# Weight splits in pieces of 256 columns, and two orders of work changed, in a three-block transformer forward pass

## The chip, the cores and the metric

The kernel runs on one core of a Trainium2 chip. Its time is the device time of one launch in microseconds (us). A core has four engines that compute, each with an instruction stream of its own: TensorE (PE in the profile, with PEld for its weight loads), VectorE (DVE), ScalarE (ACT) and GpSimd (POOL). SyncE (SP) issues most of the DMA transfers. The streams are tied together by semaphores alone: an instruction adds to a counter when it is done, and another engine waits for a value of it.

## What is computed

A sequence of 512 positions of width 1024 passes through three blocks in fp32. Each adds an attention or mixing part, a feed-forward part and a gated embedding to the residual h:

```python
def first_block(x, p, positions, ...):
    h = x
    for i in range(2):
        hn = rms_norm(h, attn_norm[i])
        # i == 0: differential attention with a relative bias
        # i == 1: latent attention; its keys and values come from
        #         shared_latent_kv: rms_norm(h, kv_norm) @ w_dkv, ...
        h = h + mix
        h = h + conv_gated_ffn(rms_norm(h, ffn_norm[i]), ffn_w_in[i], ...)
        h = h + per_layer_embedding(h, p[i], ple_norm[i], ple_w_proj[i], ple_w_gate[i])
    return h

def second_block(x, p, ...):
    h = rms_norm_2(x, mix_norm_g)
    z = h @ w_in                      # 23 column tiles of 128
    (nq, kc, vc, ks_, vs_, kw, vw, ng, cu, gq, gk, gv, ga, gr) = jnp.split(z, split_at, axis=-1)
    y_nsa  = nsa_attention(...)       # compressed, selected and window keys
    y_conv = conformer_conv(cu, ...)  # depthwise convolution, layer norm
    o = gla_chunked(gq, gk, gv, log_a)    # gated recurrence: 8 chunks of 64 positions, 4 heads
    y_gla  = rms_norm_2(o, ...) * jax.nn.silu(gr)
    x = x + jnp.concatenate([y_nsa, y_conv, y_gla], axis=-1) @ w_out
    x = x + (silu(norm(x) @ ffn_w_gate) * (norm(x) @ ffn_w_up)) @ ffn_w_down
    x = x + (p @ ple_w_proj) * sigmoid(norm(x) @ ple_w_gate)
    return rms_norm_2(x, final_norm_g)
```

## The kernel before

**Products.** Activations lie transposed in SBUF, features on the partitions and the 512 positions in the free dimension. An output tile is 128 features by 512 positions in PSUM and is summed over 128-row chunks of the input, 8 of them where the input is 1024 wide. To keep fp32 accuracy, weights and activations are each held as a rounded part and its remainder (hi and lo), and a chunk takes three matmuls: hi by hi, hi by lo, lo by hi (L506 to L508 in `tile`, L524 to L526 in `first_tile`, the first tile behind a norm, which takes its inputs chunk by chunk as DVE makes them). So a usual tile is 24 matmuls.

**Weights.** All weights come as one stream of 314 groups through a ring of three slots. For each group SP issues the DMA into `slots` (L452) as soon as the tiles of the group three earlier are done; ACT copies it into `w_hi`, which rounds it (L1863); POOL subtracts to make `w_lo` (L2343), in one instruction for the whole group, and adds to `weights_split`; PE waits for that in `weights()`. Of the groups, 218 have 1024 columns, 48 have 1408 (second feed-forward matrices), 24 have 1280 (`ple`), 16 have 512 (`a_wo`) and 8 have 1536 (`b_pair`).

**Takers.** DVE takes each tile out of one of two PSUM buffers and adds to `tile_taken`; PE may begin tile t when tile t-2 is taken. Between the parts DVE also makes the next input: the gain times h, rounded (`rounding`, L1062), and its remainder (`remainder`, L1068), for 8 chunks. Behind the first block's embedding (`ple0`) two such inputs are made, as block two's attention has two norms' gains on one h: `b_g_hi` and `b_g_lo` along with the last tiles of `ple0`, for the projection `b_dkv` (3 tiles), then `g_hi` and `g_lo` by `gains("attn1")` for `b_dq` (4 tiles). Only then does DVE take the first three tiles of `b_dkv` (`down`, L1156).

**End of the input product of block three.** PE's order there is written out by hand: in the loop over the 23 tiles of `c_in`, small products stand behind certain tiles. Behind tile 19 `compressed_scores(0)`; behind tile 20 `compressed_scores(1)`, `conv_squares()` (L923) and `recurrence_out(0)` (L945, L947: 8 chunks, each three small products); behind tile 21 `recurrence_out(1)` and some more; then tile 22. `recurrence_out(1)` writes the part of the bank `turn` that `recurrence_out(0)` does not, and waits until ACT has made the state sums of the second pair (`gl_sum`).

## Time and profile before

| | us |
|---|---|
| median of 3 runs | 2287.8 |
| lowest and highest | 2279.61, 2292.81 |
| the profiled execution, its time | 2286.76 |
| the profiled execution, its span | 2285.0 |
| mean granted TensorE clock over the span | 0.986 of full |

Times are read from one profiled execution; us in the trace count from the span's start. Busy time is a sum over instructions, so it doesn't tell by itself what an engine cost the kernel: that is in the idle time of the engine that bounds it, and in what ended each idle stretch. An entry like `[2.64 <-POOL w_lo L2343]` says that the engine stood idle for 2.64 us before the instruction, and that the wait ended with POOL's instruction of line 2343. Consecutive matmuls overlap in the trace (0.39 us each, one begun about every 0.23 us), and so do the two halves of a row marked x2 that are merged.

### The profile page before, as it was taken

How to read it: one execution, taken by the hardware profiler on the slowest of the kernel's cores; microseconds unless marked ns; L12 is line 12 of the kernel's file. 1: busy time of each engine (PE TensorE's matmuls, PEld its weight loads, DVE VectorE, ACT ScalarE, POOL GpSimd, SP SyncE). 2: the span in 40 equal slices, each digit the busy share in tenths (PEclk: the TensorE clock that was granted, in tenths of full speed). 3: DMA queues.
4: the chain of work that ended last, by engine and by line, in shares of the span. 5: the costliest groups of instructions: out<-in, count | busy, mean ns of one | idle time of the engine just before them, and what ended most of it. 6: DMA issues, size and time to landing. Idle time of an engine off the chain costs nothing.

```text
span 2285.0 us, 25747 instructions
## 1 busy us (share of the span) xinstructions
PE 2207.8 (97%) x9948; PEld 1719.4 (75%) x9948; DVE 1282.9 (56%) x2189; ACT 930.0 (41%) x1528; POOL 822.2 (36%) x323
## 2 busy tenths in 40 slices
PE   5999999999998999999999999999999999999997
PEld 3777678888886677667888888877774588888885
DVE  5777675554247687783565552286946643333224
ACT  4567443333233466663343332232227632222223
POOL 2232354444443212122444444434320144444442
PEclk8999999999999999999999999999998999999999
DMA  7211233333222211102233332226310033333222
GB/s 255 65 56 56 76 95 100 96 99 107 93 92 77 69 47 33 47 29 83 92 100 95 100 105 97 92 89 194 120 56 19 25 96 94 100 94 109 101 85 83
DMA packets 58793, 200.99 MB, mean 88 GB/s; under 512 B 6608, under 2 KB 10208, under 8 KB 58672
## 3 DMA queue, kind: packets, MB, share of 16 engines
q1 hardware_dynamic: 55808, 194.94, 26.5%
q10 hardware_dynamic: 2864, 4.40, 0.6%
q8 instruction: 80, 1.31, 0.2%
q14 instruction: 41, 0.34, 0.0%
HBM read 197.19 MB, written 7.38 MB: 90 GB/s over the span
## 4 chain that ended last, share of the span: by engine, by line
PE 85%; DVE 8%; ACT 3%; issue 2%; DMA 1%; POOL 0%; SPq 0%; DVEq 0%; ACTq 0%
PE lin L506 23%; PE lin L507 23%; PE lin L508 23%; PE obank L797 2%; PE scores L775 1%; PE turn L606 1%; DVE arena L1084 1%; PE scores L779 1%; PE scores L991 1%; PE scores L639 1%; PE lin L524 1%; DVE arena L1533 1%; PE obank L682 1%; PE lin L525 1%; DVE g_lo L1068 1%
## 5 line engine op out<-in xcount | busy, mean ns | idle before, releaser
L2343 POOL TENSOR_TENSOR w_lo<-slots,w_hi 128x1024 fp32r<-128x1024 f32 (+4 forms) x314 | 815.1, 2598 | 1437.6 <-ACT w_hi L1863 1437.6
L1863 ACT ACTIVATE w_hi<-slots 128x1024 fp32r<-128x1024 f32 (+4 forms) x314 | 349.0, 1111 | 597.2 <-DMA slots<-in_w_ffn_in 276.9
L506 PE MATMUL lin<-g_hi,w_hi 128*128 128x512 f32 x1416 | 557.1, 393 | 0.0
L507 PE MATMUL lin<-g_lo,w_hi 128*128 128x512 f32 x1416 | 551.8, 390 | 0.0
L508 PE MATMUL lin<-g_hi,w_lo 128*128 128x512 f32 x1416 | 551.8, 390 | 0.0
L506 PEld LDWEIGHTS lin<-g_hi,w_hi 128*128 128x128 f32 x1416 | 266.3, 188 | 65.1 <-issue 9.6
L507 PEld LDWEIGHTS lin<-g_lo,w_hi 128*128 128x128 f32 x1416 | 266.4, 188 | 56.9 <-issue 1.9
L508 PEld LDWEIGHTS lin<-g_hi,w_lo 128*128 128x128 f32 x1416 | 266.2, 188 | 55.7
L1136 DVE TENSOR_TENSOR h<-lin,h 128x512 f32<-128x512 f32 x72 | 49.7, 690 | 306.2 <-PE lin L508 297.1
L506 PE MATMUL lin<-f_hi,w_hi 128*128 128x512 f32 x528 | 205.4, 389 | 0.0
L507 PE MATMUL lin<-f_lo,w_hi 128*128 128x512 f32 x528 | 205.4, 389 | 0.0
L508 PE MATMUL lin<-f_hi,w_lo 128*128 128x512 f32 x528 | 205.4, 389 | 0.0
L1928 ACT ACTIVATE arena<-arena,vec 128x512 f32<-128x512 f32 x88 | 71.9, 817 | 129.0 <-DVE arena L1208 128.9
L1883 ACT ACTIVATE arena<-h 128x512 f32<-128x512 f32 x72 | 45.2, 628 | 193.2 <-DVE arena L1084 144.7
L1208 DVE TENSOR_TENSOR arena<-lin,r 128x512 f32<-128x512 f32 x88 | 60.8, 691 | 104.9 <-PE lin L508 104.6
L1211 DVE SCALAR_TENSOR_TENSOR arena<-arena,vec 128x512 f32<-128x512 f32 x88 | 74.0, 841 | 79.1 <-ACT arena L1928 79.1
L506 PEld LDWEIGHTS lin<-f_hi,w_hi 128*128 128x128 f32 x528 | 99.1, 188 | 20.8
L508 PEld LDWEIGHTS lin<-f_hi,w_lo 128*128 128x128 f32 x528 | 99.1, 188 | 20.6
L507 PEld LDWEIGHTS lin<-f_lo,w_hi 128*128 128x128 f32 x528 | 99.1, 188 | 20.4
L506 PE MATMUL lin<-c_mix_hi,w_hi 128*128 128x512 f32 x176 | 73.6, 418 | 2.6 <-POOL w_lo L2343 2.6
L1839 DVE TENSOR_TENSOR arena<-lin,r 128x512 f32<-128x512 f32 x22 | 15.2, 692 | 103.1 <-PE lin L508 103.1
L1214 DVE SCALAR_TENSOR_TENSOR arena<-arena,vec 128x512 f32<-128x512 f32 x88 | 70.2, 798 | 3.1
(427 smaller groups left out, 3508.8 us busy)
## 6 DMA issues: line engine op xcount, KB each, us to landing
slots<-in_w_ffn_in SPq DMA_DIRECT2D x132, 512.0 KB, 3.5
slots<-in_w_ffn_out SPq DMA_DIRECT2D x48, 704.0 KB, 4.0
slots<-in_w_ple SPq DMA_DIRECT2D x24, 640.0 KB, 3.8
slots<-in_w_a_qkv SPq DMA_DIRECT2D x24, 512.0 KB, 3.5
slots<-in_w_c_in SPq DMA_DIRECT2D x23, 512.0 KB, 3.5
slots<-in_w_b_wo SPq DMA_DIRECT2D x16, 512.0 KB, 3.5
slots<-in_w_b_pair SPq DMA_DIRECT2D x8, 768.0 KB, 4.2
slots<-in_w_a_wo SPq DMA_DIRECT2D x16, 256.0 KB, 2.6
```

Of the source, the lines that this page charges most:

```text
L506: pe.matmul(bank[:, parity, :], hi, x_hi, start=k == 0, stop=False)
L507: pe.matmul(bank[:, parity, :], hi, x_lo, start=False, stop=False)
L508: mm = pe.matmul(bank[:, parity, :], lo, x_hi, start=False, stop=k == len(rhs) - 1)
L797: mm = pe.matmul(obank[:, j * P:S], b_v[:, par, x, j * P:(j + 1) * P], b_pts[x][:, j, j * P:S], start=j == 0, stop=j == NQ - 1)
L1136: ve.tensor_tensor(h[:, c, :], lin[:, (t + j) % 2, :], h[:, c, :], ALU.add).then_inc(q.tile_taken, 1)
L1208: ve.tensor_tensor(f_u[:, k, 2:S + 2], lin[:, (t0 + k) % 2, :], r[:, :], ALU.mult)\
L1211: ve.scalar_tensor_tensor(out=f_c[:, k, :], in0=f_u[:, k, 1:S + 1], scalar=vec[:, w + 1:w + 2], in1=f_c[:, k, :], op0=ALU.mult, op1=ALU.ad ...
L1214: ve.scalar_tensor_tensor(out=f_c[:, k, :], in0=f_u[:, k, 0:S], scalar=vec[:, w:w + 1], in1=f_c[:, k, :], op0=ALU.mult, op1=ALU.add).then_ ...
L1863: ac.activation(w_hi[:, slot, at_], slots[:, slot, at_], ACT.Copy).then_inc(q.hi_made, 1)
L1883: ac.activation(dst, h[:, c, :], ACT.Square).then_inc(q.h_squared, 1)
L1928: ac.activation(f_c[:, k, :], f_u[:, k, 2:S + 2], ACT.Identity, bias=vec[:, w + 3:w + 4], scale=vec[:, w + 2:w + 3]).then_inc(q.f_first, 1)
L2343: po.tensor_tensor(w_lo[:, slot, at_], slots[:, slot, at_], w_hi[:, slot, at_].bitcast(F32), ALU.subtract).then_inc(q.weights_split, 1)
```

## The change

Three parts, which do not depend on one another.

1. POOL's split of a weight group is cut into instructions of 256 columns (`PIECE`): 2 for a group of 512, 4 for 1024, 5 for 1280, 6 for 1408 (the last of 128 columns) and 1536. Only the first waits for ACT, and only the last adds to `weights_split`. 314 instructions become 1360.
2. `tile` takes a table of things to issue behind given chunks. `compressed_scores(1)` goes behind chunk 3 of tile 20; the two `recurrence_out` are cut in halves of 4 chunks, of which the first stays behind tile 20, the next two go behind chunks 2 and 5 of tile 21, the last behind tile 21.
3. `gains("attn1")` is cut in two: DVE makes 4 chunks, takes the first tile of `b_dkv`, makes the other 4, and then takes the second and third tile.

```diff
+PIECE = 2 * P
...
-                    if after and k == after[0]:
-                        after[1]()
+                    if after and k in after:
+                        after[k]()
...
-            def recurrence_out(x):
+            def recurrence_out(x, half):
                 pe.wait_ge(q.gl_bd, 4)
                 pe.wait_ge(q.gl_mask, 2)
                 wait(pe, q.gl_sum, 2 * x)
-                for n in range(NCH):
+                for n in range(4 * half, 4 * half + 4):
...
-                mm.then_inc(q.gl_out, 1)
+                if half == 1:
+                    mm.then_inc(q.gl_out, 1)
...
-                    tile(t, t % 2, weights("c_in", j), 0, mix)
+                    between = {20: {3: lambda: compressed_scores(1)},
+                               21: {2: lambda: recurrence_out(0, 1), 5: lambda: recurrence_out(1, 0)}}.get(j)
+                    tile(t, t % 2, weights("c_in", j), 0, mix, after=between)
...
                 if j == 20:
-                    compressed_scores(1)
                     conv_squares()
-                    recurrence_out(0)
+                    recurrence_out(0, 0)
                 if j == 21:
-                    recurrence_out(1)
+                    recurrence_out(1, 1)
...
-            def gains(name):
-
-                for c in range(DC):
+            def gains(name, chunks_):
+
+                for c in chunks_:
                     rounding(g_hi, name, c)
                     remainder(g_hi, g_lo, name, c, rounded[0], q.h_gained)
-                rounded[0] += DC
+                if chunks_[-1] == DC - 1:
+                    rounded[0] += DC
...
-            gains("attn1")
+            gains("attn1", range(0, 4))
...
-            for j in range(3):
+            down(0, 0, "ckv")
+            gains("attn1", range(4, DC))
+            for j in range(1, 3):
                 down(j, j, "ckv")
...
-                po.tensor_tensor(w_lo[:, slot, at_], slots[:, slot, at_], w_hi[:, slot, at_].bitcast(F32),
-                                 ALU.subtract).then_inc(q.weights_split, 1)
+                for x in range(0, at_.stop, PIECE):
+                    some = slice(x, min(x + PIECE, at_.stop))
+                    last = po.tensor_tensor(w_lo[:, slot, some], slots[:, slot, some],
+                                            w_hi[:, slot, some].bitcast(F32), ALU.subtract)
+                last.then_inc(q.weights_split, 1)
```

POOL's stream at its beginning (first row: group 0 to 23, the weights of `a_qkv`), before:

```order
L2343 TENSOR_TENSOR w_lo<-slots,w_hi 128x1024 x24
L2343 TENSOR_TENSOR w_lo<-slots,w_hi 128x512 x16
L2343 TENSOR_TENSOR w_lo<-slots,w_hi 128x1024 x44
L2343 TENSOR_TENSOR w_lo<-slots,w_hi 128x1408 x16
L2343 TENSOR_TENSOR w_lo<-slots,w_hi 128x1280 x8
```

And after, where two rows are one group of 1024 columns:

```order
L2352 ISA
L2352 TENSOR_TENSOR w_lo<-slots,w_hi 128x256 [waits hi_made]
L2352 TENSOR_TENSOR w_lo<-slots,w_hi 128x256 x3
L2352 TENSOR_TENSOR w_lo<-slots,w_hi 128x256 [waits hi_made]
L2352 TENSOR_TENSOR w_lo<-slots,w_hi 128x256 x3
```

The groups keep their order; each has become a run of short instructions with one wait ahead of it.

DVE's stream between `ple0` and `b_dkv` before, from the last chunk of `b_g_lo` on (the L1062 and L1068 rows left out are six more pairs; `arena<-lin,r` is the taking of a `b_dkv` tile):

```order
L1068 SCALAR_TENSOR_TENSOR b_g_lo<-h,vec,b_g_hi 128x512
L1084 TENSOR_TENSOR arena<-arena 128x512
L1062 TENSOR_SCALAR g_hi<-h,vec 128x512
...
L1068 SCALAR_TENSOR_TENSOR g_lo<-h,vec,g_hi 128x512
L1156 TENSOR_TENSOR arena<-lin,r 128x512 x3
L1461 SCALAR_TENSOR_TENSOR arena<-arena,vec 128x512 x2
```

And after:

```order
L1072 SCALAR_TENSOR_TENSOR b_g_lo<-h,vec,b_g_hi 128x512
L1089 TENSOR_TENSOR arena<-arena 128x512
L1066 TENSOR_SCALAR g_hi<-h,vec 128x512
...
L1072 SCALAR_TENSOR_TENSOR g_lo<-h,vec,g_hi 128x512
L1161 TENSOR_TENSOR arena<-lin,r 128x512
L1066 TENSOR_SCALAR g_hi<-h,vec 128x512
...
L1072 SCALAR_TENSOR_TENSOR g_lo<-h,vec,g_hi 128x512
L1161 TENSOR_TENSOR arena<-lin,r 128x512 x2
L1466 SCALAR_TENSOR_TENSOR arena<-arena,vec 128x512 x2
```

The first take has moved ahead of the last four pairs of `g_hi` and `g_lo`; the second and third stay behind all of them.

PE's stream between tile 20 and tile 21 of `c_in` before, from the last matmul of tile 20 to the first of tile 21 (left out are seven more pairs of L945 and L947):

```order
L508 MATMUL lin<-c_mix_hi,w_lo 128x512
L933 MATMUL scores<-arena 128x31 x16
L923 MATMUL stat<-cosb,consts 128x512
L923 MATMUL stat<-sinb,consts 128x512
L945 MATMUL turn<-low,g 128x64
L947 MATMUL turn<-low,g 64x64 x2
...
L506 MATMUL lin<-c_mix_hi,w_hi 128x512
```

And after, from the last matmul of tile 20 into tile 21:

```order
L510 MATMUL lin<-c_mix_hi,w_lo 128x512
L925 MATMUL stat<-cosb,consts 128x512
L925 MATMUL stat<-sinb,consts 128x512
L947 MATMUL turn<-low,g 128x64
L949 MATMUL turn<-low,g 64x64 x2
...
L508 MATMUL lin<-c_mix_hi,w_hi 128x512
L509 MATMUL lin<-c_mix_lo,w_hi 128x512
L510 MATMUL lin<-c_mix_hi,w_lo 128x512
...
L947 MATMUL turn<-low,g 128x64
L949 MATMUL turn<-low,g 64x64 x2
```

The scores are gone from there (they stand in the middle of tile 20 now), and the small products of the recurrence come in runs of 4 pairs with 9 large matmuls between one run and the next, instead of in runs of 8.

## Rows read from the trace of the kernel before

**Rows 1.** The page, busy time of each engine (share of span, instructions).

```profile
PE 2207.8 (97%) x9948; PEld 1719.4 (75%) x9948; DVE 1282.9 (56%) x2189; ACT 930.0 (41%) x1528; POOL 822.2 (36%) x323
```

**Rows 2.** Groups by form, POOL: busy us, mean ns of one, idle before and its releaser.

```profile
L2343 POOL TENSOR_TENSOR w_lo<-slots,w_hi 128x1024 fp32r<-128x1024 f32 x218 | 539.3, 2476 | 954.5 <-ACT w_hi L1863 954.5
L2343 POOL TENSOR_TENSOR w_lo<-slots,w_hi 128x512 fp32r<-128x512 f32 x16 | 21.3, 1331 | 56.4 <-ACT w_hi L1863 56.4
```

**Rows 3.** Timeline, POOL and DVE, before ffn0: start us, us, instruction, idle before.

```profile
293.15 5.65 POOL L2343 TENSOR_TENSOR w_lo<-slots,w_hi 128x1024 fp32r<-128x1024 f32 x2 [2.64 <-ACT w_hi L1863]
293.70 2.84 DVE L1068 SCALAR_TENSOR_TENSOR g_lo<-h,vec,g_hi 128x512 fp32r<-128x512 f32 x1
```

**Rows 4.** Timeline at the end of ple0, DVE and PE.

```profile
675.97 3.40 DVE L1068 SCALAR_TENSOR_TENSOR b_g_lo<-h,vec,b_g_hi 128x512 fp32r<-128x512 f32 x1
713.30 0.47 PE L524 MATMUL lin<-b_g_hi,w_hi 128*128 128x512 f32 x1 [1.77 <-issue]
```

**Rows 5.** Timeline in b_dkv, DVE and PE.

```profile
724.38 2.77 DVE L1068 SCALAR_TENSOR_TENSOR g_lo<-h,vec,g_hi 128x512 fp32r<-128x512 f32 x1
730.62 1.28 DVE L1156 TENSOR_TENSOR arena<-lin,r 128x512 f32<-128x512 f32 x2
731.45 0.77 PE L506 MATMUL lin<-b_g_hi,w_hi 128*128 128x512 f32 x1 [5.57 <-DVE arena L1156]
```

**Rows 6.** Windows, PE: window, us, busy (instructions), granted clock, DMA share, GB/s.

```profile
430.00:440.00 10.00, 10.00 (x46) 1.00 0.26 85
731.20:734.60 3.40, 3.15 (x8) 0.51 0.00 0
789.20:792.60 3.40, 3.35 (x6) 0.50 0.39 159
1692.70:1700.50 7.80, 7.80 (x77) 1.00 0.26 67
1700.50:1707.40 6.90, 6.90 (x23) 0.51 0.01 2
1714.20:1721.00 6.80, 6.80 (x22) 0.50 0.27 77
```

**Rows 7.** Timeline in and near block two's attention, DVE and PE.

```profile
785.45 3.74 DVE L1533 SCALAR_TENSOR_TENSOR arena<-arena,vec 128x512 f32<-128x512 f32 x1
789.25 1.22 PE L811 MATMUL obank<-arena,consts 128*128 128x512 f32 x1 [2.06 <-DVE arena L1533]
819.41 0.50 PE L612 MATMUL stat<-p_in_hi,ones_r 128*128 128x512 f32 x1 [1.52 <-DVE b_sq_lo L1545]
850.61 0.67 PE L811 MATMUL obank<-arena,consts 128*128 128x512 f32 x1 [0.40 <-DVE arena L1540]
1021.41 0.47 PE L506 MATMUL lin<-b_o_hi,w_hi 128*128 128x512 f32 x1 [1.72 <-DVE b_o_lo L1116]
```

**Rows 8.** Timeline at three more places where PE stands idle.

```profile
46.03 1.83 DVE L1394 TENSOR_TENSOR a_sq_lo<-arena,a_sq_hi 128x512 fp32r<-128x512 f32 x1 [6.45 <-ACT arena L1998]
111.76 0.92 PE L639 MATMUL scores<-arena 64*128 64x384 f32 x4 [1.00 <-DVE small L1358]
1543.40 0.47 PE L524 MATMUL lin<-c_mix_hi,w_hi 128*128 128x512 f32 x1 [1.58 <-issue]
```

**Rows 9.** Timeline where POOL's split is the last thing or nearly so.

```profile
296.05 0.50 PE L524 MATMUL lin<-g_hi,w_hi 128*128 128x512 f32 x1 [2.46 <-POOL w_lo L2343]
305.06 5.21 POOL L2343 TENSOR_TENSOR w_lo<-slots,w_hi 128x1024 fp32r<-128x1024 f32 x2 [6.26 <-ACT w_hi L1863]
1578.38 4.88 DVE L1604 TENSOR_TENSOR g<-arena,vec 64x248 f32<-64x248 f32 x2
1580.38 0.50 PE L506 MATMUL lin<-c_mix_hi,w_hi 128*128 128x512 f32 x1 [2.64 <-POOL w_lo L2343]
```

**Rows 10.** Timeline in the steady part of ffn0_in, POOL and DVE.

```profile
421.49 2.40 POOL L2343 TENSOR_TENSOR w_lo<-slots,w_hi 128x1024 fp32r<-128x1024 f32 x1 [2.83 <-ACT w_hi L1863]
427.81 0.69 DVE L1208 TENSOR_TENSOR arena<-lin,r 128x512 f32<-128x512 f32 x1 [0.53 <-PE lin L508]
```

More of the change, by code:

```diff
@@ L627, in lin_ @@
                         tile(TILE["a_qkv"] + 3 * s + j, (TILE["a_qkv"] + 3 * par + j) % 2, w, 0, gs,
-                             after=(1, lambda: norm_sums("attn0")) if s == 0 and j == 1 else None)
+                             after={1: lambda: norm_sums("attn0")} if s == 0 and j == 1 else None)
                 def score(k):
```

## The prediction, made before the changed kernel ran

> **What bounds the kernel now.** I read the busy times first. The reader is to see that TensorE is busy 97% of the span and no other engine above 56% [rows 1]; POOL, which the first part makes busier, stands at 36%. So the change can pay only where PE stands idle or runs at a lower clock, and can cost only where PE already waits for POOL or would begin to. Next I read PE's timeline for idle time and what ended it, then the granted clock in windows, and last, at each place, what DVE and POOL did just before.
>
> The pattern to see is that DVE's and POOL's instructions stretch each other. L1068, which reads two tensors in SBUF, takes 0.75 us when nothing is beside it; beside a split it took 2.84 us [rows 3], 3.40 us [rows 4] and 2.77 us [rows 5]. A two-tensor instruction in the attention of block two took 3.74 us [rows 7]. In each case the DVE instruction began shortly after a split and ended with it. Some of these stand on PE's path.
>
> **Part 1, the pieces: price.** The mean split takes 2.476 us for 1024 columns and 1.331 us for 512 [rows 2]. The difference, 1.145 us for 512 columns, is 0.57 us for 256, and 1.331 - 1.145 = 0.19 us is fixed. So a piece is an estimated 0.76 us, and four are 3.04 us where one was 2.48; with the undisturbed 2.40 us [rows 10] four are about 2.9 us. A group of 1024 gets 0.5 us longer. The 1046 added instructions make POOL 1046 x 0.19 = about 200 us busier, 45% of the span, still with much idle time. That price holds if an instruction of 256 columns has the same fixed part; no such instruction is in the trace, so I bound it by nothing (pieces overlap, as the two halves of a row x2 do) and by twice 0.19.
>
> **Part 1, what it gives.** DVE need no longer wait for the rest of a split of 2.4 us but only for the rest of a piece, up to 0.76 us. Where the wait stood on PE's path, PE gets it back:
> - Start: DVE's L1394 took 1.83 us, ahead of PE's first long wait in attention [rows 8]; at its usual length about 0.8 us less. Three steps of block one's attention with waits like 111.76 [rows 8], 0.4 us each: 1.2.
> - From `ple0` to `b_dkv`: idle 1.77 us [rows 4], behind the stretched 675.97 and others like it. The same place before block three: 1.58 [rows 8]; I take 1.6.
> - Block two's attention: 2.06 us at 789.25 with a stretched L1533 just ahead; 1.52 at 819.41; 0.40 at 850.61 and the like in four further steps, 2.0 together; 1.72 at 1021.41, of which 1.0 [rows 7]. Behind 789.25 the clock fell to 0.50 of full for 3.40 us [rows 6]; at full clock half of that, 1.7, would do. I take 1.5.
>
> Sum without the `ple0` place: 0.8 + 1.2 + 1.6 + 2.06 + 1.5 + 1.5 + 2.0 + 1.0 = 11.6 us. The cover that a shorter DVE wait might fall behind is the split itself, which now ends later; that is the next item.
>
> **Part 1, what it takes.** DVE's instruction now goes between two pieces, and the split pays. That matters where the split ends last, or nearly.
> - First tile of ffn0 at 296.05: idle 2.46 us, ended by POOL [rows 9]. The split took 2.84 us of the 5.65 for two [rows 3]. In pieces it is 2.9 plus one or two DVE instructions between, about 1.0: 3.9, so +1.1.
> - `c_in` at 1580.38: idle 2.64 us, ended by POOL, beside two DVE instructions stretched to 4.88 us in sum [rows 9]. +0.4 and three more DVE instructions of about 0.57 between the pieces: +2.1.
> - The third group of ffn0: its split is the first of the two at 305.06 [rows 9], so it ends near 307.3, some 0.24 us before PE's tile. 0.5 for the pieces plus two DVE instructions of 0.75, less the 0.24: +1.65 (I round up 1.76 less some overlap). The same in block two's feed-forward: 3.3 together. In block three's two places of that sort DVE has less to do: +0.3.
> - The short groups of `a_wo`, whose splits end close to the tile: +0.7.
>
> Sum: 1.1 + 2.1 + 3.3 + 0.3 + 0.7 = 7.5 us. In the steady part of a feed-forward nothing is lost: the split begins at 421.49 and its tile is wanted at about 427.2, just ahead of the take of the tile before it at 427.81 [rows 10], so it may last 5.7 us against 2.9 for four pieces plus some DVE instructions between. SP and its DMAs are not moved: they wait for tiles, not for splits.
>
> **Part 3, the earlier take.** PE stood idle for 5.57 us at 731.45, until DVE took the first tile of `b_dkv`, behind all 8 pairs of `g_hi` and `g_lo` [rows 5]. After the change the take stands behind 4 pairs. A pair is 1.19 us (0.48 + 0.75, a little overlapped), so from 719.1, where the pairs begin, it comes at about 723.9, and tile 1 ends on PE only at about 725.9: the wait is gone. What is late next: the other 4 pairs end at about 723.9 + 0.6 + 4.8 = 729.3, and the second take, which the first tile of `b_dq` waits for, at about 730; PE wants it at 725.9 + 5.5 = 731.4. So 1.4 us are left over, unless a stretched L1068 (2.77 us, 2 us too long [rows 5]) falls into the second half, which the pieces prevent. Queued behind the early take on DVE are the last four pairs, which nobody wants before 731. Behind the wait the clock fell to 0.51 for 3.4 us [rows 6]: 8 matmuls that take 1.8 us at full clock. Without the idle time I expect no fall, and take 1.4 for it. Parts 1 and 3 here: 1.77 + 5.57 + 1.4 = 8.7 us.
>
> **Part 2, the halves.** PE's work is the same; only its order changes. What can be won is the clock. Between tiles 20 and 21 PE ran small products: 77 matmuls from 1692.7 to 1700.5 at full clock; then the granted clock fell to 0.51 for 6.9 us, most of tile 21, and again to 0.50 from 1714.2 to 1721.0, behind the small products after tile 21 [rows 6]. At full clock these 13.7 us would be about 6.9 shorter. Both falls came behind 5 to 9 us of nothing but small products. After the change no run of them is longer than about 3 us, with 9 large matmuls (2 us) between the runs. Against this: the share of small products in the whole stretch is what it was, and part of them now stands inside tiles. A fall could come later, or be one where there were two. There are three more entries into and out of small products, at some 0.1 us each. Bounds: -7.5 (neither falls, and the stretch closes up) and 0. I take -5, nearer to no fall, since a 10 us stretch with a few breaks elsewhere holds the full clock (430 to 440 [rows 6]). The new wait: the first half of `recurrence_out(1)` inside tile 21 needs ACT's state sums, two short ACT instructions behind the first product's end. Queued behind it on PE are the last two chunks of tile 21. With three chunks (2.0 us) between, I cost it at nothing; were that cover gone, it would be under 1 us.
>
> **The sum.** Against the profiled execution's own 2286.76 us (span 2285.0 and 1.8 around it): -11.6 - 8.7 + 7.5 - 5.0 = -17.8, so 2269.0. The median of the three runs is 1.0 above the profiled one, so the forecast is 2270 us.
>
> **Rule against row.** What decides part 1 is whether the two engines change over between two instructions of POOL that follow each other without a wait. The row shows it: of the two splits at 293.15 that lasted 5.65 us in sum, with no wait between, the L1068 that began at 293.70 ended at 296.54, in the middle of the pair [rows 3], not at its end, 298.80. The Trainium skill, "SBUF — State Buffer", section "SBUF: two separate sides", calls the shared ports an exclusive lock that the first one holds for its whole instruction; by that rule too, the trace agrees. But "GPSIMD Engine Reference", section "2.1 Instruction dispatch", in the Trainium skill says that each of its cores begins the next instruction as soon as its own share is done, and nothing brings the cores together between consecutive ones. By that the ports might never be free between short pieces.
>
> **The rivals.**
> - *The clock still falls in `c_in`.* For it: the same small products in the same 30 us. Against: the runs are cut to a third. Part 2 gives 0: -12.8, 2275 us.
> - *A piece costs more, or DVE gets less.* With twice the fixed part a group of 1024 is 1.2 us longer, not 0.5, and more places lose: 12 instead of 7.5, while part 1 wins 7 of its 11.6. -7 - 8.7 + 12 - 5 = -8.7: 2279 us. For it: no piece this short is in the trace.
> - *Pieces hold the ports like one instruction.* Part 1 wins nothing and lengthens splits (+3, as no DVE instruction goes between), part 3 gives 7.0, part 2 gives 5: -9, 2279 us. Against it: the changeover at 296.54 [rows 3].
> - *Better.* No clock fall, and the splits that are late start no later than now: -7.5 in part 2 and losses near 2: about -26, 2261 us.
> - *Slower.* In the feed-forwards' first products (132 tiles) the split outlasts its cover. Four pieces are 2.9 us, and with a DVE instruction of 0.75 behind each, 5.9 against the 5.7 allowed [rows 10]. It decides from 17.8 / 132 = 0.13 us a tile; at 0.3 a tile it is +40 - 18, so 2309 us. Against it: DVE has only some three instructions a tile that meet a split.
>
> **How the numbers follow.** Forecast (2265 to 2274) 44%; clock still falls 19%; dearer pieces 13%; ports not released 7%; better 9%; slower 8%. The range from 2259 to 2283 takes in all cases but the last, and leaves out their outer ends too. A difference within 0.5% (11.4 us) is about what a measurement of this kernel can't tell from no change. Faster by more, below 2276.4: 43 of the forecast's 44, 12 of the clock's 19 and the 9: 64%. Slower: 8%. Within: the rest, 28%.
>
> **What would show it.** Pieces of about 0.73 to 0.76 us on POOL and L1068, L1533 never above about 1.6 us; in place of idle 2.06 at 789.25 and 1.77 at 713.30 less than 0.5; the waits for POOL at the first tile of ffn0 and in `c_in` longer by 1 and 2 us; no wait of 5.57 us in `b_dkv` and full clock behind it; full clock in tiles 21 and 22 of `c_in`. The prediction is wrong if DVE's instructions still stretch to over 2 us beside a run of pieces, or if PE waits for POOL in the steady part of a feed-forward.

## The result: a third of the gain that was forecast

| | median us | lowest and highest | executions |
|---|---|---|---|
| before | 2287.2 | 2277.95, 2294.14 | 20 |
| changed | 2280.7 | 2277.54, 2282.88 | 20 |

The ratio is 0.9978, with a 95% interval from 0.9967 to 0.9988: 5 us faster by the ratio, 6.5 by the medians, where 17.8 were forecast. The profiled execution has a span of 2279.8 us against 2285.0, so the traces can be compared for the same 5 us. The mean granted clock is 0.986 in both.

First the page of the changed kernel, busy time of each engine, against [rows 1]:

```profile
PE 2205.3 (97%) x9948; PEld 1719.2 (75%) x9948; DVE 1228.8 (54%) x2189; ACT 932.0 (41%) x1528; POOL 1053.4 (46%) x1369
```

POOL is 231 us busier (about 200 were forecast) and DVE 54 us less, since it is blocked for less time. Both engines did what part 1 was to make them do. The groups by form on POOL, against [rows 2]:

```profile
L2352 POOL TENSOR_TENSOR w_lo<-slots,w_hi 128x256 fp32r<-128x256 f32 x1312 | 1020.7, 810 | 1201.9 <-ACT w_hi L1870 1201.8
L2352 POOL TENSOR_TENSOR w_lo<-slots,w_hi 128x128 fp32r<-128x128 f32 x48 | 27.8, 579 | 0.0
```

A piece takes 0.81 us on the mean, with DVE's instructions going between; 0.76 was estimated. The median piece took 0.74 us. On DVE three remainders, against the 2.77 us of [rows 5]; the first stands just ahead of the pieces that begin at 725.92, the other two beside them:

```profile
724.18 0.75 DVE L1072 SCALAR_TENSOR_TENSOR g_lo<-h,vec,g_hi 128x512 fp32r<-128x512 f32 x1
725.96 1.25 DVE L1072 SCALAR_TENSOR_TENSOR g_lo<-h,vec,g_hi 128x512 fp32r<-128x512 f32 x1
728.12 1.09 DVE L1072 SCALAR_TENSOR_TENSOR g_lo<-h,vec,g_hi 128x512 fp32r<-128x512 f32 x1
```

An instruction of 0.75 us alone now waits for the rest of one piece at most, 0.3 to 0.5 us here, and the longest L1072 in the whole trace is 1.25 us. The ports change hands between two pieces that follow each other without a wait. That is what the lock of the Trainium skill's "SBUF — State Buffer" (section "SBUF: two separate sides") predicts: by that rule, the trace agrees, and the rival built on the Trainium skill's "GPSIMD Engine Reference" (section "2.1 Instruction dispatch") is out.

Then where PE waits. The view of waits sums them by what ended them (us in total, times, longest). These are the changed kernel's first lines for POOL and DVE:

```profile
PE lin L508 <- POOL w_lo L2352: 14.3, 7, 3.8
PE stat L614 <- DVE a_sq_lo L1399: 9.4, 2, 9.1
PE lin L526 <- DVE g_lo L1072: 8.9, 3, 6.3
PE lin L526 <- POOL w_lo L2352: 3.2, 1, 3.2
```

and the same two lines for POOL in the kernel before:

```profile
PE lin L506 <- POOL w_lo L2343: 4.7, 2, 2.6
PE lin L524 <- POOL w_lo L2343: 2.5, 1, 2.5
```

PE's waits for POOL went from 7.2 to 17.5 us. In the timeline they are these, to be read against [rows 5, 7, 9]:

```profile
243.81 0.62 PE L508 MATMUL lin<-a_o_hi,w_hi 128*128 128x512 f32 x1 [2.16 <-POOL w_lo L2352]
295.88 0.80 PE L526 MATMUL lin<-g_hi,w_hi 128*128 128x512 f32 x1 [3.15 <-POOL w_lo L2352]
311.58 0.50 PE L508 MATMUL lin<-g_hi,w_hi 128*128 128x512 f32 x1 [0.70 <-POOL w_lo L2352]
729.85 0.50 PE L508 MATMUL lin<-b_g_hi,w_hi 128*128 128x512 f32 x1 [2.32 <-POOL w_lo L2352]
788.06 0.51 PE L508 MATMUL lin<-b_cq_hi,w_hi 128*128 128x512 f32 x1 [2.65 <-POOL w_lo L2352]
816.90 0.50 PE L508 MATMUL lin<-b_cq_hi,w_hi 128*128 128x512 f32 x1 [1.98 <-POOL w_lo L2352]
1137.05 0.50 PE L508 MATMUL lin<-g_hi,w_hi 128*128 128x512 f32 x1 [0.74 <-POOL w_lo L2352]
1579.80 0.80 PE L508 MATMUL lin<-c_mix_hi,w_hi 128*128 128x512 f32 x1 [3.79 <-POOL w_lo L2352]
```

The first was 2.02 us before. Three of the eight (729.85, 788.06, 816.90) are at places where the prediction had booked a gain and no loss. The waits for DVE that stood there are gone (5.57, 2.06 and 1.52 us), and a wait for the split has come up behind them. POOL's rows say why:

```profile
725.92 7.93 POOL L2352 TENSOR_TENSOR w_lo<-slots,w_hi 128x256 fp32r<-128x256 f32 x8 [8.85 <-ACT w_hi L1870]
782.08 9.61 POOL L2352 TENSOR_TENSOR w_lo<-slots,w_hi 128x256 fp32r<-128x256 f32 x10 [18.72 <-ACT w_hi L1870]
810.80 6.04 POOL L2352 TENSOR_TENSOR w_lo<-slots,w_hi 128x256 fp32r<-128x256 f32 x6 [19.11 <-ACT w_hi L1870]
```

At 810.80 the six pieces of a group of 1536 columns took 6.04 us; before it was one instruction of 3.9. POOL had stood idle for 19 us ahead of it, so its 46% busy share says nothing here: the split starts when ACT's copy is done, PE's tile stands a few us behind, and DVE's instructions go between the pieces.

Last the clock, in windows (us, busy, granted clock, DMA share, GB/s), against [rows 6]. The last but one covers tiles 21 and 22 of `c_in` and all the small products around them:

```profile
295.30:302.00 6.70, 6.12 (x14) 0.50 0.05 21
817.50:820.80 3.30, 3.30 (x9) 0.50 0.00 0
1012.10:1015.40 3.30, 3.30 (x4) 0.50 0.01 2
1018.90:1022.20 3.30, 3.30 (x8) 0.50 0.00 0
1578.70:1585.40 6.70, 5.60 (x13) 0.50 0.96 327
1695.00:1720.00 25.00, 25.00 (x159) 1.00 0.22 64
1732.30:1739.00 6.70, 6.10 (x24) 0.50 0.01 1
```

Part 2 did what it was to do: full clock where 13.7 us had been at half. Part 3 took away the fall at 731. But four falls are new or longer there (295, 817, 1012 to 1022, 1578). Between 60 and 2240 us the stretches at half clock sum to 37.5 us before and 37.5 us after: all that parts 2 and 3 won in clock was lost in the clock elsewhere.

To see where the 5 us come from I set the start of each matmul of one trace against the start of the same one in the other (both have 9948). After minus before, by stretch:

| stretch of before, us | forecast | measured | what |
|---|---|---|---|
| to 242 | -2.0 | -1.8 | steps of attention; the start gives nothing |
| 242 to 290 | +0.7 | +0.9 | `a_wo` |
| 290 to 320 | +2.7 | +4.7 | splits of ffn0; 2.8 of it clock |
| 700 to 740 | -8.7 | -7.3 | waits gone; new wait for POOL 2.3 |
| 775 to 823 | -5.0 | +1.0 | waits for DVE gone; for POOL 4.6, clock 1.6 |
| 840 to 1000 | -2.0 | -2.2 | five steps of 0.4 |
| 1010 to 1025 | -1.0 | +3.3 | wait unchanged, clock fell |
| 1137 | +1.7 | +1.1 | split of ffn1 |
| 1543 to 1555 | -1.6 | -2.4 | end of `ple1` |
| 1580 to 1586 | +2.1 | +2.2 | `c_in`: split 1.15, the rest clock |
| 1690 to 1725 | -5.0 | -6.1 | part 2 |
| elsewhere | +0.3 | +1.4 | small steps, the largest 0.5 |

### The profile page after: what moved, and what is told of

Same layout as the page of the kernel before. It is cut to its first block, busy times and chain, and to the rows that moved or that the text cites. A ratio compares the mean times of both kernels' runs of the same rounds, so it can differ in the third digit from the quotient of the medians.

```text
span 2279.8 us, 26795 instructions
## 1 busy us (share of the span) xinstructions
PE 2205.3 (97%) x9948; PEld 1719.2 (75%) x9948; DVE 1228.8 (54%) x2189; ACT 932.0 (41%) x1528; POOL 1053.4 (46%) x1369
## 4 chain that ended last, share of the span: by engine, by line
PE 91%; DVE 2%; DMA 2%; ACT 2%; POOL 1%; issue 1%; SPq 0%; DVEq 0%; ACTq 0%
PE lin L508 25%; PE lin L510 24%; PE lin L509 24%; PE scores L777 2%; PE obank L799 2%; PE turn L608 2%; POOL w_lo L2352 1%; PE scores L641 1%; PE scores L781 1%; PE lin L526 1%; PE lin L527 1%; PE lin L528 1%; PE obank L684 1%; PE scores L994 1%; DMA a_bias_by_distance<-a_bias_rows 1%
## 5 line engine op out<-in xcount | busy, mean ns | idle before, releaser
L2352 POOL TENSOR_TENSOR w_lo<-slots,w_hi 128x256 fp32r<-128x256 f32 x1360 | 1046.3, 801 | 1201.9 <-ACT w_hi L1870 1201.8
L1216 DVE SCALAR_TENSOR_TENSOR arena<-arena,vec 128x512 f32<-128x512 f32 x88 | 89.9, 1021 | 77.9 <-ACT arena L1935 77.9
L1219 DVE SCALAR_TENSOR_TENSOR arena<-arena,vec 128x512 f32<-128x512 f32 x88 | 75.1, 853 | 3.1
```

Of the source, the lines that this page charges most:

```text
L1216: ve.scalar_tensor_tensor(out=f_c[:, k, :], in0=f_u[:, k, 1:S + 1], scalar=vec[:, w + 1:w + 2], in1=f_c[:, k, :], op0=ALU.mult, op1=ALU.ad ...
L1219: ve.scalar_tensor_tensor(out=f_c[:, k, :], in0=f_u[:, k, 0:S], scalar=vec[:, w:w + 1], in1=f_c[:, k, :], op0=ALU.mult, op1=ALU.add).then_ ...
L2352: last = po.tensor_tensor(w_lo[:, slot, some], slots[:, slot, some], w_hi[:, slot, some].bitcast(F32), ALU.subtract)
```

## The experiments

The theory after the result: parts 2 and 3 are worth some 12 us. The pieces cost about as much as they win, because a split that ends last gets longer by the pieces and by the DVE instructions between them, and because the clock falls behind the longer waits. The rivals: the pieces are worth nothing either way, and parts 2 and 3 gave less than they seem to; or the pieces cost a little everywhere.

Every ratio below is to the kernel before as it ran in the same comparison. Its median lay between 2285.7 and 2288.9 us in the four comparisons of the experiments, so medians from different ones can be set against each other to about 3 us only.

### One part at a time

e1 is the changed kernel with one instruction a group again:

```diff
-                for x in range(0, at_.stop, PIECE):
+                for x in range(0, at_.stop, at_.stop):
```

> Parts 2 and 3, each weight group split in one instruction as before. My theory after the result: the pieces cost about 7 us net (splits that end last, and clock falls behind the longer waits), so without them the time is 12 us below the kernel before, near 2275. The rival, that the pieces are worth nothing either way and parts 2 and 3 gave less than they seem to: the same as the changed kernel, 6 to 7 us below the kernel before, near 2280.5.

Measured: 2275.7 us, ratio 0.9955 (0.9938 to 0.9971). That is what the theory expected: without the pieces the kernel is 5 us faster than with them, though the intervals of the two ratios overlap a little (the changed kernel's begins at 0.9967).

e2 is the kernel before with part 1 alone, the same loop over pieces that the change has.

> Part 1 alone. My theory: 4 to 7 us slower than the kernel before, near 2292, with the new waits for POOL in the attention of block two and a longer wait in the first feed-forward. The prediction on record for this part: 4.1 to 5.9 us faster (11.6 and the 1.8 at the end of ple0 won, 7.5 lost), near 2281.5. The rival that pieces are worth nothing: within 1 us of before.

Measured: 2288.7 us against 2285.7, ratio 1.0011 (0.9999 to 1.0023). So the part costs 3 us rather than 4 to 7, at the edge of what can be told from nothing. What the prediction on record said of it is refuted.

e3 is part 3 alone (the gains in two halves with the first take between), e5 part 2 alone (the table of `between`).

> Part 3 alone. If the wait of 5.6 us is gone and the clock stays up without the pieces too: 7 us below the kernel before, near 2280. If the take still comes late because a remainder in the second half of the gains is stretched by a whole split (the reason for which the prediction coupled parts 1 and 3): 4 to 5 us below, with a wait of 1 to 2 us for the second take.

> Part 2 alone. The prediction's step and the difference between the runs of parts 2 and 3 and of part 3 alone both say about 5 us below the kernel before: full clock in tiles 21 and 22 of c_in. If the clock falls there in this kernel too, 0 to 2 us below.

Measured: e3 2281.2 us against 2285.7, ratio 0.9976 (0.9960 to 0.9992); e5 2282.6 against 2288.8, ratio 0.9970 (0.9956 to 0.9984). Part 2 gives 6 us, and its trace has full clock there, granted clock in the window's fourth number:

```profile
1695.00:1725.00 30.00, 30.00 (x185) 1.00 0.19 56
```

Part 3 gives 4.5 by the medians (5.5 in e3's trace between 728 and 740 us), and what is left of the wait comes from neither of the two mechanisms that I had named. In e3's timeline the third tile of `b_dkv` waits neither for the take nor for a stretched remainder, but for its weights:

```profile
727.16 0.50 PE L508 MATMUL lin<-b_g_hi,w_hi 128*128 128x512 f32 x1 [1.19 <-POOL w_lo L2353]
```

In the kernel before that group's split ended at 726.6, 4.8 us ahead of the tile; the wait of 5.57 us had covered it. With whole splits 1.2 us of wait now shows, with pieces 2.3. Together: -4.5 and -6.2 for parts 3 and 2 alone, -10.0 for both (e1), +3.0 for the pieces, and -6.5 for all three. By the medians the parts add up within a microsecond; by the ratios, times 2287 us, they do so within 3 us (in the same order -5.5 and -6.9, -10.3, +2.5, -5.0), which is no more than their intervals allow.

### Where the pieces cost

e4 keeps the pieces only where a stretched DVE instruction stood on PE's path and the split had time to spare:

```diff
+                piece = PIECE if name in ("a_qkv", "ple0", "ple1", "ple2") or name == "b_pair" and n - first >= 6 else at_.stop
```

> Parts 2 and 3, pieces only for the groups of a_qkv, of the three ple and of the last ten b_pair; one instruction for all others. My theory: those are the groups at which DVE's stretch stood on PE's path and the split had 3 us or more to spare, so the pieces win about 5 us there and lose none: 17 us below the kernel before, near 2270. If the gains at the start are taken up by a later wait for a DMA, as in the changed kernel: 15 us below. If pieces give nothing anywhere: as e1.

Measured: 2265.3 us, ratio 0.9905 (0.9885 to 0.9924). 20 us below before, more than expected of it.

e6 goes the other way: pieces everywhere but at 33 groups, those whose split ended last and all of `a_wo`.

```diff
+                piece = at_.stop if (name[:3] == "ffn" and name[4:] == "_in" and n - first < 4 or (name, n - first) in (("b_dkv", 2), ("b_pair", 2), ("b_pair", 4), ("c_in", 2), ("c_in", 6)) or name[:4] == "a_wo") else PIECE
```

> The changed kernel, but with one instruction per group at the places where a split ended last in its trace: groups 0 to 3 of each feed-forward's first product, the third of b_dkv, the third and fifth of b_pair, the third and seventh of c_in, all of a_wo. Some 270 groups keep their pieces. My theory, that the pieces cost only where the split ends last and by the clock's falls behind those waits: within 3 us of the chosen version, near 2266. The rival, that pieces cost a little everywhere (132 feed-forward tiles whose cover shrank): near the changed kernel, 2275 or more.

Measured: 2264.3 us, ratio 0.9904 (0.9887 to 0.9921), the same as e4 although it has 1208 pieces of 256 columns where e4 has a fifth of that. That rules out a cost everywhere. In e6 the steady tiles of the feed-forwards still have their pieces and lose nothing. In its view of waits:

```profile
PE lin L508 <- POOL w_lo L2353: 5.7, 3, 2.8
PE lin L526 <- POOL w_lo L2353: 2.4, 1, 2.4
```

8.1 us where the changed kernel has 17.5.

e10 and e11 take e6's exceptions apart: e10 keeps those of the feed-forwards, `c_in` and `a_wo`, e11 the three of block two.

> Of the exceptions of e6 only those in the large products: feed-forward groups 0 to 3, the third and seventh of c_in, a_wo. Against the changed kernel 0.7 + 0.7 + 0.7 + 1.3 us less waiting for POOL and about 1 us in a_wo, 4 to 5 us in sum; with the two longer stretches at half clock behind these waits (at 295 and 1579) back at their old length another 3.4. So 2272 to 2276. If the loss was all in the attention of block two: no change, 2280.

> Of the exceptions of e6 only those of block two: the third group of b_dkv, the third and fifth of b_pair. 1.75 us less waiting at the third tile of b_dkv, 2.3 less at the third pair's product and 1.7 for the clock there, 1 at the other: 5 to 6 us less than the changed kernel, 2275. If the waits for DVE come back in full there: 2 us less, 2279.

Measured: e10 2273.8 us, ratio 0.9949 (0.9936 to 0.9962), as expected. e11 2278.8, ratio 0.9971 (0.9960 to 0.9982): 2 us below the changed kernel, the smaller of the two gains expected of it, and its interval overlaps the changed kernel's. In e11's timeline the waits for DVE are back:

```profile
786.59 0.51 PE L614 MATMUL stat<-p_in_hi,ones_r 128*128 128x512 f32 x1 [2.72 <-DVE b_sq_lo L1552]
815.90 0.50 PE L614 MATMUL stat<-p_in_hi,ones_r 128*128 128x512 f32 x1 [1.52 <-DVE b_sq_lo L1552]
```

So in block two's attention one wait is exchanged for another of the same size, whichever way the split is cut. Against the changed kernel e10 gives 7 us and e11 2, but e6, which has both, gives 16. The waits add up: the span less PE's busy time is 74.5 us in the changed kernel, 70.9 in e10, 72.4 in e11 and 68.2 in e6. The time at half clock does not: 37.5, 34.1, 41.0 and 17.1 us between 60 and 2240. What is more than additive is clock.

### Other sizes of a piece

e7 has `PIECE = 4 * P`, e12 `PIECE = P`, in the changed kernel.

> The changed kernel with pieces of 512 columns everywhere, 2 for a group of 1024. Fixed cost 0.17 us a group instead of 0.5, one place less for a DVE instruction to go between, DVE waits up to 1.3 us instead of 0.75. If the loss comes from DVE instructions going between the pieces, it shrinks by more than the gain: about 2273, between the changed kernel and the chosen version. If pieces were good because they are short, 2280 or above.

> The changed kernel with pieces of 128 columns, 8 for a group of 1024. By the fixed part of 0.19 us a group of 1024 gets another 0.75 us longer alone, and twice as many gaps in which a DVE instruction goes first. If the price is the number of pieces and what goes between them: POOL near 1300 us busy, the waits for POOL up by 1 to 2 us at each of 8 places, 10 to 15 us above the changed kernel, near 2293. If the steady feed-forward tiles run out of cover (8 pieces are 3.7 us, with DVE instructions between over 5.7), much more, 2320 and up.

Measured: e7 2270.5 us, ratio 0.9924 (0.9909 to 0.9938), a little better than expected. e12 2298.4, ratio 1.0048 (1.0035 to 1.0061), 18 us above the changed kernel where 10 to 15 were expected and 40 by the other case. Its waits for POOL:

```profile
PE lin L508 <- POOL w_lo L2352: 24.9, 11, 6.4
PE lin L526 <- POOL w_lo L2352: 9.5, 2, 6.6
```

34.4 us against 17.5 with 256 columns. With 512 columns it was 11.5:

```profile
PE lin L508 <- POOL w_lo L2352: 8.5, 5, 2.7
PE lin L526 <- POOL w_lo L2352: 3.0, 1, 3.0
```

With whole groups (e1) it was 8.0. So the waits for POOL follow the number of pieces. The time does not all the way: 512 columns are better than whole groups, as they still let DVE in half way and give it one place to go between instead of three. The median piece took 0.46 us with 128 columns, 0.74 with 256 and 1.29 with 512, and the whole split of 1024 took 2.41: some 0.18 us fixed and 0.56 for 256 columns, as the prediction had worked out.

The traces also tell waits from clock. PE's work is the same in all of these kernels, so its busy time changes with the clock alone, or nearly so, and the rest of the span is waiting. One profiled execution each, in us:

| | span | PE busy | rest |
|---|---|---|---|
| before | 2285.0 | 2207.8 | 77.2 |
| changed | 2279.8 | 2205.3 | 74.5 |
| e1, no pieces | 2273.0 | 2199.7 | 73.3 |
| e2, pieces alone | 2286.9 | 2209.4 | 77.5 |
| e4, chosen groups | 2263.9 | 2193.7 | 70.2 |
| e6, all but 33 groups | 2262.4 | 2194.2 | 68.2 |
| e7, 512 columns | 2269.0 | 2203.8 | 65.2 |
| e12, 128 columns | 2297.2 | 2212.0 | 85.2 |

Against e1, pieces of 256 columns everywhere cost 1.2 us of waiting and 5.6 us of clock: what they win and lose in waits nearly cancels, and most of their price is clock (the mean clock over all executions, 0.990 for e1 and 0.986 for the changed kernel, points the same way). By waiting alone e7 is the best of all.

### A try for more

e8 adds to e4 pieces of 768 columns for two groups of `b_pair` and pieces of 256 for `c_in` from the eleventh group on; e15 adds only the second.

> The chosen version with two additions: the third and fifth group of b_pair in two pieces of 768 columns, where DVE's instruction stretched to 3 and 3.5 us keeps PE waiting for 2.7 and 1.5 us, and pieces of 256 for c_in from the eleventh group on, where a wait of 1.9 us has come up beside POOL's selects and splits. If both work: 3 to 5 us below the chosen version, near 2261. If the pieces of 768 only change a wait for DVE into one for POOL: 2 us below.

> The chosen version with pieces also for c_in from the eleventh group on, the second of e8's two additions alone. It takes away the wait of 1.9 us beside POOL's selects. If e8's loss against e4 came from the pieces of 768 in b_pair: 2263 to 2264. If it came from stretches at half clock elsewhere: 2265 to 2268 with falls near 775 or 1003 though nothing was changed there.

Measured: e8 2267.9 us, ratio 0.9912 (0.9895 to 0.9928); e15 2269.1, ratio 0.9913 (0.9900 to 0.9927). Neither is better than e4, and the intervals overlap. Both took the wait of 1.90 us in `c_in` away (e8 cut the others, 2.70 and 1.52, to 1.98 and 0.31), and the profiled execution of e15 has a span of 2263.3 us, less than e4's 2263.9. But its other executions reach 2273.25. That points away from waits and to the clock, which the next two runs test.

### Waits or place in time

e9, e13 and e14 write the sum of squares ahead of ffn0 several times over, with the same result: a delay, with all waits kept.

```diff
+                for _ in range(2 if name == "ffn0" else 0):
+                    pe.matmul(stat[:, :], ones, sq_sum, start=True, stop=True)
```

> The kernel of e6 with eight additional matmuls of 512 columns (the norm's sum of squares ahead of the first feed-forward's tile 1, written again with the same result), which move everything after 300 us by an estimated 8 x 0.2275 = 1.8 us and change no wait. If whether the clock falls is set by the waits alone, the later stretches at half clock are those of e6 and the median rises by 1.8 us, to about 2266. If it also hangs on where in time a wait lies, other stretches fall, and the median moves by 1.8 us plus or minus whole stretches, each worth 1.7 us.

Measured: 2274.0 us, ratio 0.9951 (0.9935 to 0.9967). But the delay was not what I had reckoned:

```profile
301.11 7.03 PE L493 MATMUL stat<-arena,consts 128*128 128x512 f32 x16
```

Each of these matmuls is two records of 0.43 us, not one of 0.23, so eight cost 6.9 us. Of the 9.7 us that the median rose, 6.9 is the added work. The run decides nothing by itself, so e13 (e6's kernel) and e14 (e4's) add two, 1.7 us.

> The kernel of e6 with two additional matmuls at 301 us, 0.86 us each by the trace of e9, so everything behind is moved by 1.7 us and no wait is changed. If the waits alone set the clock's falls: 1.7 us above e6 within the noise, the same mean clock over its executions (0.990), 2266. If the place in time of a wait matters as well: other stretches at half clock than in e6, and a median that differs from e6 + 1.7 by 2 us or more.

> The same for the kernel of e4: waits alone, 2267 and a mean clock of 0.991; place in time too, some other clock and 2269 or more, since e4 had hardly any fall to lose.

Measured: e13 2270.7 us, ratio 0.9918 (0.9905 to 0.9932), 6.4 above e6; e14 2271.6, ratio 0.9926 (0.9914 to 0.9938), 6.3 above e4. But e4, e6 and the two new runs come from three comparisons. By the ratios the rises are 3 and 5 us, and each pair of intervals overlaps. Against 1.7 us of added work the medians thus point to more, and do not show it by themselves; the traces do show where it came from. From 310 to 760 us e13 runs 1.4 to 1.7 us behind e6, with the same waits to within 0.5 us. Then come stretches at half clock that e6 doesn't have. First e6, then e13:

```profile
770.00:790.00 20.00, 14.96 (x70) 1.00 0.13 43
```

```profile
772.00:792.00 20.00, 15.59 (x62) 0.83 0.11 40
```

Behind them e13 is 3.9 us late, and so it reaches the last waits of block two's attention. In e6, in the window around these, and in e13 (window, us, busy, granted clock):

```profile
1000.00:1020.00 20.00, 15.76 (x58) 1.00 0.08 27
```

```profile
1002.00:1022.00 20.00, 15.44 (x50) 0.83 0.06 24
```

The waits are the same three, and behind them e13 is 7.2 us late. First e6, then e13:

```profile
1001.13 0.90 PE L608 MATMUL turn<-consts,g 128*128 128x128 f32 x4 [1.45 <-DVE g L1531]
1003.39 1.98 PE L777 MATMUL scores<-arena 128*128 128x512 f32 x4 [1.36 <-DVE arena L1540]
1008.53 0.47 PE L508 MATMUL lin<-b_o_hi,w_hi 128*128 128x512 f32 x1 [1.72 <-DVE b_o_lo L1121]
```

```profile
1005.06 0.90 PE L610 MATMUL turn<-consts,g 128*128 128x128 f32 x4 [1.45 <-DVE g L1533]
1007.32 3.45 PE L779 MATMUL scores<-arena 128*128 128x512 f32 x4 [1.36 <-DVE arena L1542]
1014.10 0.47 PE L510 MATMUL lin<-b_o_hi,w_hi 128*128 128x512 f32 x1 [1.73 <-DVE b_o_lo L1123]
```

And the kernel before and the changed one, over the same part of the program, with 15.44 us busy in both:

```profile
1005.00:1025.00 20.00, 15.44 (x78) 1.00 0.09 27
```

```profile
1003.00:1023.00 20.00, 15.44 (x61) 0.83 0.08 28
```

So the same waits come with the full clock or with stretches at half of it. In the 17 traces these three came with none at all (before, e3, e4, e6, e9), with 3.4 us (e2, e5, e10, e15) or with 6.8 and more (after and the other seven). The stretches read here all lie behind waits or runs of small products; whether one comes also hangs on where in time those lie. That is shown for this place, by one profiled execution of each kernel: up to 775 us e13 and e9 have the same waits (e6 too, to within 0.5 us), the added matmuls have put them 1.7 and 6.8 us later than e6, and of the three only e13 has the stretches. What of a kernel's alignment decides it stays open.

## Why the prediction was wrong

**What bounds the kernel; what the port does.** Right. PE's waits were the ones to look at, DVE's instructions wait for the rest of a piece only (1.25 us at most for L1072, where the prediction allowed 1.6), and a piece costs what was worked out.

**Part 3.** The mechanism was right and the size off. 7.0 was booked (5.57 of wait and 1.4 of clock); the stretch of the traces shows 4.7 at that tile, and e3 gives 4.5. I asked what would be late next on DVE and found 1.4 us to spare, but did not ask it of the weights of the same tile: the third group of `b_dkv` came 4.8 us ahead of a tile that was to begin 5.6 us earlier.

**Part 2.** Right in mechanism, and near in size: 5 forecast, 6.1 in the traces, 6.2 in e5. The new wait for ACT's sums cost nothing. One of its reasons did not bear on the choice: the stretch from 430 to 440 us was given as one "with a few breaks", and [rows 6] shows 10.00 us busy of 10.00.

**Part 1, the losses.** 7.5 forecast. At the places named the waits came out near the forecast (0.7 for 1.1 at 296, 0.9 for 1.65 in ffn0's third group, 1.1 for 1.65 in ffn1, 1.15 for 2.1 in `c_in`). The step that failed is the list of places. I took those where the split was last or within 0.3 us of it *in the trace of before*. Where a change removes a wait, the tile behind it comes earlier by the same amount, and the split's spare time must be read against that. At the pair's product near 789 the split had 2.9 us to spare; the pieces and what goes between took 2.5 of it, and the 2 us and more by which PE came earlier took it below nothing. The prediction's line "the cover that a shorter DVE wait might fall behind is the split itself, which now ends later; that is the next item" names the mechanism, and the next item then left out `b_dkv` and `b_pair`.

**Part 1, the gains.** 11.6 forecast. The five steps of 0.4 came as forecast (2.2 for 2.0), and the steps of block one and the end of `ple1` a little larger (1.8 for 1.2, 2.4 for 1.6). The 2.06, 1.5 and 1.5 of block two were given back to POOL and to the clock, the 1.0 at 1021 did not come (its wait is 1.72 in both), and of the 0.8 at the start nothing came. There PE was 4.8 us ahead by 31 us and waited 9.15 us instead of 5.33 at 47, since ACT waited 12.96 us for a DMA that SP issues behind its bias transfers, at 36.05 now and at 36.1 before:

```profile
36.05 0.48 SPq L454 DMA_DIRECT2D slots<-in_w_a_qkv  x1
43.78 1.06 ACT L1870 ACTIVATE w_hi<-slots 128x1024 fp32r<-128x1024 f32 x1 [12.96 <-DMA slots<-in_w_a_qkv]
```

The 1.77 us at 713 are gone in all 13 traces with pieces there, but in e3's too, where the splits are whole; e1 and e5 have them (1.86 and 1.71). So with whole splits it hangs on how DVE's and POOL's instructions happen to meet, and the pieces cannot be given all of it.

**The clock.** The second step that failed: the prediction counted falls that would go and none that would come. The new and longer ones cost about 4 us at 295 and 1579 (2.8 and 1.0) and 5 at 817 and 1012 to 1022 (1.6 and 3.3), where parts 2 and 3 took about as much away. In its own terms 9.9 of the 17.8 us were waits and 7.9 (5.0, 1.5 and 1.4) clock; the profiled executions show 2.7 and 2.5. That a fall came near 1010 us was not to be read from the rows of before: e3 and e6 have the same waits there without one. The prediction's rival "the clock still falls" looked only at `c_in`, where it did not fall.

**The rivals.** That pieces do not release the ports is out. Dearer pieces, with part 1's losses near 12 and its gains near 7, comes closest to what was measured, but for another reason: not the piece's fixed cost was larger, more places were late. The slower rival, that the steady feed-forward tiles run out of cover, is refuted by e6, and by the changed kernel itself, in which PE waits for POOL eight times in all. Even with e12's pieces of 128 columns it is 13 times, and the loss of 18 us stays below what 132 tiles at 0.3 us would give.

## What to carry to other kernels

Cutting a long instruction so that another engine gets at a shared port in between is a trade: the cut one gets longer by its fixed cost and by everything that goes between, and it pays only where the other engine is last and the cut one has time to spare. Make that choice group by group; here the same edit gave +3 us everywhere alone, and 20 us below before (with parts 2 and 3) where it was chosen, against 10 for parts 2 and 3 without it. Of the latter difference the traces show 3.1 us in waits and 6.0 in clock, and only the waits are shown to come from the choice. When a wait is removed, take its length off the spare time of everything else that the same instruction waits for, weights too.

Where a fall of the clock can lie behind any wait, a single trace prices a change of a few us badly: compare the mean clock of the executions with their times before a mechanism is credited.

## What was not expected of the hardware

The spread of the kernel's time from 2278 to 2294 us is largely clock. Each execution has its mean granted clock on record: in the comparison of e1 the kernel before went from 2279.8 us at 0.986 to 2293.2 at 0.982. A stretch of 3.4 us at half clock loses 1.7 us and lowers the mean by 0.00075, so 0.001 is worth 2.3 us, if PE has no wait in the stretch that hides the loss. Over the executions of before the time falls by 1.3 to 1.6 us for 0.001. The means over the executions were 0.985 before, 0.986 after, 0.990 for e1, 0.991 for e4, 0.990 for e6 and 0.989 for e13 and e14. So of e4's 20 us below before 8 to 14 are clock (PE's busy time is 14.1 us shorter in its trace), while of the changed kernel's 6.5 it is 2 to 3.

A delay of 1.7 us without any new wait brought stretches at half clock into two kernels (17.1 to 27.3 us of them in e6's, 13.7 to 20.5 in e4's, between 60 and 2240) and raised their profiled spans by 6.5 and 4.7 us. A version is thus tuned for its own alignment too, and e4 and e6 may lose part of their lead with the next edit.
